# Moving the transposes of the activated rows between the gate and the up products of the next expert tile, and the first weight gather ahead of the row gathers

**Profile.** The page is one execution under the profiler, slowest core; times in us unless marked ns, Lnnn a source line. Parts: engine busy times, 40 slices in busy tenths (PEclk is TensorE's granted clock), DMA queues, the critical chain, the costliest instruction groups (busy, mean ns, idle before and its releaser), DMA issues.

```text
span 2093.9 us, 31571 instructions; the slowest of 8 cores (2072.4 to 2093.9 us)
## 1 busy us (share of the span) xinstructions
PE 1299.2 (62%) x10432; PEld 741.3 (35%) x10432; DVE 1000.3 (48%) x2139; ACT 720.1 (34%) x1017; POOL 390.8 (19%) x422
## 2 busy tenths in 40 slices
PE   1456555766758778778775766576516779888200
PEld 0233232333436446536543543232213334444000
DVE  1234333444446546656655778675351213222476
ACT  1222111222127547636644653143201212222232
POOL 1000000000012222232242333000011212222231
PEclk8677676777769878878787887698757989999655
DMA  9926778466748877796789767269827785855684
GB/s 161 182 64 107 133 105 128 96 121 101 104 136 223 241 221 235 224 268 198 212 253 229 217 187 216 62 166 186 162 77 257 239 296 175 288 165 162 226 286 170
DMA packets 85267, 381.12 MB, mean 182 GB/s; under 512 B 16114, under 2 KB 29119, under 8 KB 64500
## 3 DMA queue, kind: packets, MB, share of 16 engines
q0 software_dynamic: 51744, 284.47, 56.1%
q1 hardware_dynamic: 33364, 94.65, 13.5%
HBM read 494.89 MB, written 105.42 MB: 287 GB/s over the span
## 4 chain that ended last, share of the span: by engine, by line
PE 35%; DMA 24%; DVE 21%; issue 10%; ACT 8%; SPq 1%; DVEq 1%; POOL 0%; ACTq 0%; POOLq 0%
PE pb L131 30%; DMA s_A<-wbscr,s_A 6%; PE pb L135 5%; DMA s_A<-w_ada 4%; DMA s_A<-cache_v,s_xn 4%; DVE s_W L163 3%; DVE s_A L163 3%; DVE s_W L174 3%; DMA x1scr<-s_W 3%; ACT s_A L146 3%; DMA s_A<-cache_k,s_xn 2%; DMA s_W<-h2scr,s_A 2%; ACT s_W L146 2%; DVE s_A L169 2%; ACT s_sq L146 2%
## 5 line engine op out<-in xcount | busy, mean ns | idle before, releaser
L131 PE MATMUL pb<-s_A,s_W 128*128 128x129 bf16 (+2 forms) x4024 | 681.4, 322 | 167.9 <-DVE s_W L163 49.6
L131 PEld LDWEIGHTS pb<-s_A,s_W 128*128 128x128 bf16 (+1 forms) x4024 | 337.1, 107 | 500.6 <-issue 330.4
L146 ACT ACTIVATE s_W<-pb,s_cst 128x1024 bf16<-128x1024 f32 (+1 forms) x288 | 303.2, 1067 | 203.5 <-PE pb L131 193.9
L146 ACT ACTIVATE s_A<-pb 128x512 f32<-128x512 f32 (+3 forms) x195 | 141.2, 732 | 313.3 <-PE pb L131 259.1
L146 ACT ACTIVATE s_W<-pb 128x512 bf16<-128x512 bf16 (+2 forms) x178 | 106.2, 597 | 379.5 <-PE pb L131 278.1
L135 PE MATMUL pb<-s_idb,s_W 128*128 128x128 bf16 x1668 | 142.1, 236 | 146.7 <-ACT s_A L146 70.9
L131 PE MATMUL pb<-s_W,s_A 128*128 128x256 bf16 (+2 forms) x1088 | 191.2, 314 | 34.2 <-DVE s_W L174 29.1
L174 DVE CAST s_W<-s_A 128x2048 bf16<-128x2048 f32 x128 | 156.6, 1224 | 84.0 <-PE pb L131 40.4
L131 PE MATMUL pb<-s_A 64*128 64x256 bf16 (+3 forms) x1314 | 168.9, 313 | 18.0 <-DVE s_A L160 18.0
L135 PEld LDWEIGHTS pb<-s_idb,s_W 128*128 128x128 bf16 x1668 | 115.9, 106 | 171.9 <-issue 158.7
L163 DVE TENSOR_TENSOR s_W<-s_W,pb 128x512 bf16<-128x512 f32 x48 | 33.0, 688 | 230.6 <-PE pb L135 227.1
(11 more groups left out here) (168 smaller groups left out, 1393.0 us busy)
## 6 DMA issues: line engine op xcount, KB each, us to landing
wbscr<-w_exp POOLq DMA_DIRECT2D x64, 768.0 KB, 13.6
yscr<-s_W SPq DMA_DIRECT2D x48, 512.0 KB, 3.2
s_xt<-xp SPq DMA_DIRECT2D x32, 512.0 KB, 3.5
s_A<-w_ada POOLq DMA_DIRECT2D x12, 1024.0 KB, 27.3
s_A<-xp SPq DMA_DIRECT2D x16, 512.0 KB, 5.7
x1scr<-s_W SPq DMA_DIRECT2D x16, 512.0 KB, 5.2
s_A<-x1scr SPq DMA_DIRECT2D x16, 512.0 KB, 5.9
yp<-s_A SPq DMA_DIRECT2D x16, 512.0 KB, 2.8
```

The costliest lines, as they stand in the source:

```text
L131: return self._add('pe', 'c', lambda e: e.matmul(out, lhsT, rhs, start=start, stop=stop, **kw), [lhsT, rhs], [out])
L146: return self._add('act', 'c', lambda e: e.activation(out, in_, func, bias=bias, scale=scale, **kw), rd, [out, accum_out])
```

**Timings so far.**

- time, median of 3 runs: 2106.01 us (2102.48 to 2127.86)
- profiled execution: time; span of the slowest core: 2095.41 us; 2093.9 us
- spans of the 8 cores: 2072.4 to 2093.9 us
- TensorE matmuls, busy: 1299.2 us (62%)
- VectorE, ScalarE, GpSimd, busy: 1000.3 us, 720.1 us, 390.8 us
- first and last weight gather of the expert stage, issue: 1556.5 us and 1928.0 us
- granted TensorE clock, 1560 to 1600 us; 1760 to 1800 us: 0.59 and 0.67; 1.00
- share of the DMA engines, 1560 to 1580 us; 1800 to 1840 us; 1840 to 1880 us: 1.00; 0.96; 0.43

**Computes.**

```python
tw = jax.nn.softmax(tv, axis=-1) * gp[:, None]
eid = gi[:, None] * EXPERTS_PER_GROUP + ti
comb = jnp.sum(jax.nn.one_hot(eid, N_EXPERTS, dtype=jnp.float32) * tw[..., None], axis=1)
y = jnp.zeros_like(hf)
for e in range(N_EXPERTS):
    he = jax.nn.silu(hf @ p['w_gate'][e]) * (hf @ p['w_up'][e])
    y = y + comb[:, e:e + 1] * (he @ p['w_down'][e])
x = x + g2 * y
return rmsnorm(x, g_final)
```

**Patch.** The product pair is cut into `gate(i)` and `up(i)`, with one helper, `half`, for both. The SiLU activation is now in `up(i)`, ahead of its matmuls. In the loop `h_turn(i)` stands between `gate(i + 1)` and `up(i + 1)`; so in ScalarE's order the copy of the transposed rows of tile i is ahead of the SiLU of tile i + 1. Ahead of the loop the weight gather of tile 0 is issued before the row gather of tile 0. All the instructions are the same ones in another order.

```diff
-            def gate_up(i):
+            def half(i, bank, off):
                 W = WST[i % 4]
+                for dk in range(8):
+                    P.mm(bank[:], xT[i % 2][:, dk, :], W[:, off + dk * 512:off + (dk + 1) * 512],
+                         start=(dk == 0), stop=(dk == 7))
+
+            def gate(i):
+                half(i, banks['G'][i % 2], 0)
+
+            def up(i):
                 bg, bu = banks['G'][i % 2], banks['U'][i % 2]
-                for (bank, off) in ((bg, 0), (bu, 4096)):
-                    for dk in range(8):
-                        P.mm(bank[:], xT[i % 2][:, dk, :], W[:, off + dk * 512:off + (dk + 1) * 512],
-                             start=(dk == 0), stop=(dk == 7))
                 P.act(silt[i % 2], bg[:], AF.Silu)
+                half(i, bu, 4096)
                 P.tt('dve', hrow[i % 2], silt[i % 2], bu[:], ALU.mult)
...
+            load_w(0)
             load_x(0)
-            load_w(0)
             load_x(1)
             for i in range(1, 4):
                 load_w(i)
             x_turn(0)
-            gate_up(0)
+            gate(0)
+            up(0)
             x_turn(1)
             load_x(2)
             load_x(3)
             for i in range(NT):
                 if i + 1 < NT:
-                    gate_up(i + 1)
+                    gate(i + 1)
                 h_turn(i)
+                if i + 1 < NT:
+                    up(i + 1)
                 if i + 2 < NT:
                     x_turn(i + 2)
                 if i + 4 < NT:
```

**After the run.** The edit saved 0.89% of the run time.

The changed kernel took 2084.93 us (median of 10 runs, 2075.60 to 2094.75) against 2105.21 us (10 runs) of the kernel before. The ratio is 0.9911, 95% interval 0.9884 to 0.9939: 18.7 us faster, 12.8 to 24.4 us by the interval. (The ratio is taken over the fast runs and is not the quotient of the two medians, which lie 20.3 us apart.) Its profiled execution took 2088.36 us with a span of 2086.8 us on core 2, the slowest; the other cores had 2045.3 to 2083.3 us.

A forecast was written before the change was run, and what follows sets the result against it. The expert stage was taken as bound by TensorE's tile time of about 6.45 us and by weight loads. Gaps 13.5 us, less 3 us of new weight waits, plus 1 us at the start, gave 11.5 us: 2095 us, range 2083 to 2106 us.

The forecast's parts named there:

- the start was put at 1 us: Start of the expert stage: the first weight gather starts some 1.3 us earlier, which saves about 1 us.
- Rows of tile 0 behind its weights: Start of the expert stage: tile 0's transposes and copy, some 2 us, follow the landing, but the next weights are later still.
- The gap of 0.45 us in each tile: Expert loop: TensorE's wait for ScalarE's copy of transposed rows (0.60 us) goes, hidden under the up product, about 1.8 us.
- 0.50 us as the most: Expert loop: the gap was 23.1 us over 46 tiles, 0.50 us each, the most the loop can return.
- What the weights take back: Expert loop: gaps inside stretches of eight weight loads only lengthen weight waits; loads that just landed in time cost 3 us.
- about 30 x 0.45 = 13.5 us: Expert loop, 1598 to 1945 us: about 30 ScalarE copies stand in the chain of waits, worth 13.5 us.
- the loop's 10.5 us: Expert loop: the 13.5 us of copies in the chain, less 3 us for loads that will now be waited for.

**Why the prediction was right, and which of its terms failed.**

- **The time.** 2095 us was predicted, with a range of 2083 to 2106 us and 0.98 on a move within 2%. The median is 2084.93 us: inside the range, near its fast end. The forecast was 11.5 us of gain; the comparison gave 18.7 us (12.8 to 24.4).
- **The main cause.** The gain comes about half and half from two places. The first weight gather ahead of the row gathers, alone, made the kernel 10.3 us faster (ratio 0.9951, 0.9929 to 0.9973). The transposes of the activated rows between the gate and the up product, alone, made it 9.7 us faster (0.9954, 0.9926 to 0.9981). Together they gave 18.7 us, and in the traces 9.2 us at the start of the expert stage and 10.8 us in its loop over the tiles (mean of two executions).
- **The failed step: the start was put at 1 us.** It was argued that the first weight gather would go out "some 1.3 us earlier", in the place of the row gather ahead of it. But on core 1 of the kernel before the indices of the weights were ready at 1538.37 us and the token list, which the row gather needs, only at 1553.15 us. Once ahead of the row gathers, the weight gather went out 13.3 us before the list was ready, at 1543.60 us with the list at 1556.90 us on core 2, where before it went out 3.3 us behind the list. Moving 3 MB there uses transfer time that lay idle: between 1540 and 1560 us core 1 moved 34 GB/s before, core 2 158 GB/s after. The stretch from the first row gather to the transposes of tile 2 fell from 41.5 to 32.1 us. The size fits one weight gather less in the queue ahead of the rows of tile 2: at the 331 GB/s that core 1 moved from 1560 to 1600 us before, 3 MB take some 9.5 us, an estimate. With the weight gather first but held until the list was ready, the stretch was, counted from the list, only 2 us shorter than before on the four cores that can be compared. That held kernel's time, however, was a ratio of 0.9904 (0.9869 to 0.9938), no worse than the 0.9911 of the changed kernel, so that what the early issue alone brings in time is not settled.
- **Rows of tile 0 behind its weights.** It was expected that the first rows would land behind the first weights, with 2 us of transposes and copy still to come, and held to be harmless. It was harmless, but the order was another: the rows did not queue behind the weights. From the issue of the first row gather to its transposes 4.6 us passed (core 2 after), as against 4.7 us (core 1 before), and the gate product of tile 0 then waited 1.12 us for VectorE's copy, where before it had waited 9.06 us for weights.
- **The gap of 0.45 us in each tile.** That the up product hides ScalarE's copy was right: the wait for it fell from 23.6 to 1.7 us (mean of 8 cores). Its worth was put too small: the period of a tile fell by 0.60 us, from 6.45 to 5.85 us. With the weights of the first four tiles only, the two loops differed by 30.0 us (307.2 and 277.2 us), 0.64 us a tile, where I counted 0.50 us as the most. The Trainium skill, "Perfetto Trace Analysis", on the tensor engine's instructions, says that the end times of TensorE's work are estimates. The trace agrees: where nothing waits, the next row of TensorE starts 0.16 to 0.17 us ahead of the recorded end, and the period fell by 0.15 us more than the idle time recorded from such an end.
- **What the weights take back.** Of 23.1 us of gaps about 30 x 0.45 = 13.5 us were taken to lie on the path, and 3 us of these to return as waits for weights: 10.5 us. With the weights of the first four tiles only, the new loop was 30.0 us shorter than the old; with all the weight gathers it was 10.8 us shorter. So 19 us went back to the loads, where the forecast had let 12.6 us go. Over the whole stage, start included, 18.3 of 38.3 us went back, about 12 us as idle time of TensorE and 6 us as matmuls at the lower clock; that split rests on single executions. That the loop's 10.5 us came out close to the 9.7 us timed is luck: what there was to gain and what was given back were both put too small.
- **The clock.** The mean granted clock of the stage fell from 0.92 to 0.90 and 0.91 (two executions) although the loop had fewer gaps. The matmuls behind the longer waits for a load took 0.45 us each, at 1.2 GHz, against 0.23 us at 2.4 GHz behind a short one, and more matmuls ran at the low clock: 62 of 1112 in the loop before, 91 and 83 in two executions of the changed kernel, 83 with the new loop alone, but 7 of 1112 in either loop with the weights of the first four tiles only. This was not in the forecast. The Trainium skill, "TensorE: Matmul & The Clock Gate", Part 1, says that the throttled clock is the resting state and activity releases it; the rows behind the waits agree, with the 0.45 us above.

**What to carry to other kernels.**

When an engine issues transfers in program order, look up when the index of each transfer is ready, and not only where its neighbours stand: a gather behind one that waits 15 us for its own index waits with it, and swapping two lines brought about as much here as restructuring the loop. A gap that recurs in every tile can be worth more than its recorded length (here 0.60 us for 0.45 us) where TensorE is the limit, but in this loop, which also waits for loads, over half of the gain went back to the loads. A run of both loops with the loads left out shows how much there was to give.

**What the runs showed that I had not expected.**

- A 0.45 us stop between transposes and matmuls cost 0.60 us of period, and 0.64 us a tile over the loop without later loads.
- Fewer small gaps and a lower mean clock go together here (0.92 before, 0.90 and 0.91 after, in the stage). With the new loop alone the waits of 0.45 us for ScalarE were gone, and those for weights grew from 44.1 us in 13.5 waits to 53.8 us in 13.6 (means of 8 cores). With both parts of the change the matmuls' busy time in the stage hardly fell (307.1 to 306.3 us), though without the later loads it fell from 293.2 to 286.1 us.
- Two executions of the same kernel differed by 6 us in a loop of 340 us (345.1 and 339.1 us, means of 8 cores), over half of what one part of this change is worth; timing rounds of each part alone were needed to split it.
